# Filler transposes on TensorE around the last row tile, and the final norm's inverse roots on GpSimd

## The edit

Ten filler transposes take the place of TensorE's own wait for the last tile's sum (`turn_h` has the same wait), and eight more stand between `turn_h` and `route`; both sets write PSUM bank 1. In the final norm, ScalarE's square roots (with a table's warm-up ahead of them) and VectorE's mean, reciprocal and Newton step are taken out. GpSimd makes mean, power of -0.5 and Newton step in six linked operations for each group, and VectorE waits for its result.

```diff
-            def keep_warm(n):
+            def keep_warm(n, b=3):
 
                 for _ in range(n):
-                    nc.tensor.transpose(bk(3)[:, 0:P], ident, ident)
+                    nc.tensor.transpose(bk(b)[:, 0:P], ident, ident)
...
-            pe.wait_ge(h_ready, TT)
+            keep_warm(WARM // 4, 1)
             turn_h(TT - 1)
+            keep_warm(WARM // 5, 1)
             route(TT - 1)
             keep_warm(WARM // 2)
             rank(TT - 1)
...
-            fn(spare[:, 3:4], par[:, 0:1], ACT.Sqrt)
-            act.wait_ge(eps_set, 1)
             for n, (a, b) in enumerate(LAST_GROUPS):
                 for i in range(a, b):
                     act.wait_ge(rows_in[i], 32)
                     after(act, last_ss, i)
                     fn(junk2[:], h_all[:, i, :], ACT.Square, accum_out=st[:, 0, i:i + 1]).then_inc(last_ss, 1)
-                act.wait_ge(last_ss, b)
-                fn(st[:, 2, a:b], st[:, 0, a:b], ACT.Sqrt, scale=1.0 / D, bias=st[:, 7, 0:1]).then_inc(rt_ready, 1)
...
-            v.memset(st[:, 7, 0:1], EPS).then_inc(eps_set, 1)
+            v.memset(st[:, 6, 0:TT], -0.5).then_inc(powers_set, 1)
             dve.wait_ge(gfin_in, 16)
 
             for n, (a, b) in enumerate(LAST_GROUPS):
-                dve.wait_ge(last_ss, b)
-                link(mean_sq((a, b)))
-                dve.wait_ge(rt_ready, 4 + TT + n)
-                inverse_root((a, b))
+                dve.wait_ge(scale_ready, n + 1)
                 for i in range(a, b):
                     v.scalar_tensor_tensor(out=o_sb[:, i, :], in0=h_all[:, i, :], scalar=st[:, 3, i:i + 1], in1=gfin[:],
                                            op0=ALU.mult, op1=ALU.mult).then_inc(out_ready, 1)
...
+            pool.wait_ge(powers_set, 1)
+            for n, (a, b) in enumerate(LAST_GROUPS):
+                ms, y, sq, half = (st[:, j, a:b] for j in (1, 3, 4, 5))
+                pool.wait_ge(last_ss, b)
+                link(g.tensor_scalar(ms, st[:, 0, a:b], 1.0 / D, EPS, ALU.mult, ALU.add))
+                link(g.tensor_tensor(y, ms, st[:, 6, a:b], ALU.pow))
+                link(g.tensor_tensor(sq, y, y, ALU.mult))
+                link(g.tensor_tensor(sq, sq, ms, ALU.mult))
+                link(g.tensor_scalar(half, sq, -0.5, 1.5, ALU.mult, ALU.add))
+                g.tensor_tensor(y, y, half, ALU.mult).then_inc(scale_ready, 1)
```

More of the change, by code:

```diff
@@ L305, in build @@
         h_stored = [sem(f"h_stored{i}") for i in range(2)]
-        out_stored, eps_set = sem("out_stored"), sem("eps_set")
+        out_stored, powers_set, scale_ready = sem("out_stored"), sem("powers_set"), sem("scale_ready")
         meta_ready, vrep_ready = sem("meta_ready"), sem("vrep_ready")
```

## The program it belongs to

```python
def _rms_norm(x, g):
    xf = x.astype(jnp.float32)
    y = xf * lax.rsqrt(jnp.mean(xf * xf, axis=-1, keepdims=True) + EPS)
    return (y * g.astype(jnp.float32)).astype(x.dtype)

def _hybrid_layer(h, ...):
    ...
    h = h + mixed @ w_o
    h = h + _hier_moe(_rms_norm(h, ffn_norm_g), w_rg, b_rg, w_re, b_re, w_gate, w_up, w_down)
    return h

def reference(...):
    ...
    y = _rms_norm(h, final_norm_g)
    return y[:, N_PAD + N_META:]
```

## Baseline

| | before |
|---|---|
| median of 3 runs | 892.32 us (890.48 to 893.5) |
| profiled execution, its own time | 889.93 us |
| span of its trace | 888.2 us |
| PE busy | 813.6 us (92%) |
| DVE busy | 442.3 us (50%) |
| ACT busy | 401.0 us (45%) |
| POOL busy | 204.2 us (23%) |
| chain that ended last | PE 79%, DMA 7%, DVE 6%, ACT 4%, issue 2% |

### Profiler output for the unedited kernel

The page is one execution under the profiler, slowest core; times in us unless marked ns, Lnnn a source line. Parts: engine busy times, 40 slices in busy tenths (PEclk is TensorE's granted clock), DMA queues, the critical chain, the costliest instruction groups (busy, mean ns, idle before and its releaser), DMA issues.

```text
span 888.2 us, 14335 instructions
## 1 busy us (share of the span) xinstructions
PE 813.6 (92%) x4125; PEld 676.3 (76%) x4126; DVE 442.3 (50%) x884; ACT 401.0 (45%) x666; POOL 204.2 (23%) x265
## 2 busy tenths in 40 slices
PE   5999999899999999999998999987999999999940
PEld 5899998677787777588876888876777788787820
DVE  5612213433343433235557666567768556658606
ACT  6411112655565555311115343343667566657614
POOL 0126903111011100000000010112344444444220
PEclk9999999999999999999998999989999999999975
DMA  8230111122121121384333523216799998999759
GB/s 321 27 109 27 47 47 48 72 72 95 47 94 71 71 79 63 120 309 142 142 118 113 225 96 120 106 66 208 233 303 351 296 253 249 308 281 319 201 105 369
DMA packets 40816, 140.42 MB, mean 158 GB/s; under 512 B 6208, under 2 KB 6592, under 8 KB 40784
## 3 DMA queue, kind: packets, MB, share of 16 engines
q1 hardware_dynamic: 28096, 100.54, 30.7%
q0 software_dynamic: 8208, 22.70, 12.1%
q10 hardware_dynamic: 4480, 16.78, 5.2%
HBM read 108.88 MB, written 35.31 MB: 162 GB/s over the span
## 4 chain that ended last, share of the span: by engine, by line
PE 79%; DMA 7%; DVE 6%; ACT 4%; issue 2%; ACTq 0%; DVEq 0%; SPq 0%; POOLq 0%; POOL 0%
PE bank L451 14%; PE bank L452 14%; PE bank L453 14%; PE bank L728 6%; PE bank L730 5%; PE bank L729 5%; PE bank L645 4%; PE bank L647 3%; PE bank L646 3%; DMA ew_raw<-w_gu 3%; DMA acc_scratch<-y_sb,dest_s 2%; PE bank L545 2%; PE bank L664 2%; PE bank L720 2%; ACT ew_hi L992 1%
## 5 line engine op out<-in xcount | busy, mean ns | idle before, releaser
L451 PE MATMUL bank<-u_hi,w_hi 128*128 128x512 f32 (+2 forms) x496 | 181.3, 366 | 3.1 <-ACT sig L903 2.7
L452 PE MATMUL bank<-u_lo,w_hi 128*128 128x512 f32 (+2 forms) x496 | 178.4, 360 | 0.0
L453 PE MATMUL bank<-u_hi,w_lo 128*128 128x512 f32 (+2 forms) x496 | 177.4, 358 | 0.0
L1437 DVE TENSOR_TENSOR ew_lo<-ew_raw,ew_hi 128x1024 f32 (+1 forms) x96 | 112.5, 1222 | 42.4 <-ACT ew_hi L992 41.1
L992 ACT ACTIVATE ew_hi<-ew_raw 128x1024 f32 (+1 forms) x96 | 95.8, 1055 | 41.0 <-PE bank L730 28.6
L1107 DVE TENSOR_TENSOR w_lo<-raw,w_hi 128x1024 fp32r<-128x1024 f32 x34 | 48.4, 1423 | 112.1 <-ACT w_hi L809 112.1
L451 PEld LDWEIGHTS bank<-u_hi,w_hi 128*128 128x128 f32 x496 | 93.2, 188 | 14.3 <-issue 4.0
L453 PEld LDWEIGHTS bank<-u_hi,w_lo 128*128 128x128 f32 x496 | 93.3, 188 | 11.0
L452 PEld LDWEIGHTS bank<-u_lo,w_hi 128*128 128x128 f32 x496 | 93.3, 188 | 9.9
L728 PE MATMUL bank<-ew_hi,x_hi 128*128 x192 | 77.2, 402 | 2.5 <-DVE x_lo L1449 2.0
L730 PE MATMUL bank<-ew_hi,x_lo 128*128 x192 | 74.9, 390 | 0.0
(11 more groups left out here) (252 smaller groups left out, 1522.9 us busy)
## 6 DMA issues: line engine op xcount, KB each, us to landing
ew_raw<-w_gu SPq DMA_DIRECT2D x64, 512.0 KB, 6.9
raw<-w_seq SPq DMA_DIRECT2D x34, 512.0 KB, 3.3
ew_raw<-w_d SPq DMA_DIRECT2D x32, 512.0 KB, 7.4
sig_scratch<-sig ACTq DMA_DIRECT2D x16, 512.0 KB, 2.6
sig<-sig_scratch ACTq DMA_DIRECT2D x8, 1024.0 KB, 5.1
acc_scratch<-h SPq DMA_DIRECT2D x9, 512.0 KB, 2.6
u_scratch<-u SPq DMA_DIRECT2D x9, 512.0 KB, 2.9
x_in<-x SPq DMA_DIRECT2D x8, 512.0 KB, 7.5
```

Of the source, the lines that this page charges most:

```text
L451: mm(dst, wh, hi[:, cols], start=first, stop=False)
L452: mm(dst, wh, lo[:, cols], start=False, stop=False)
L453: return mm(dst, wl, hi[:, cols], start=False, stop=last_)
L1437: v.tensor_tensor(w[1], ew_raw[:, c, :], w[0].bitcast(F32), ALU.subtract).then_inc(ew_lo_ready, 1)
```

## A guess before measuring

One chain was taken to set the time at the last tile's routing, and full DMA engines in the final norm: 892.3 - 1.5 (fillers) - 0.2 (norm) = 890.6 us, range 888.0 to 893.0 us.

## On the chip

The kernel now needs 0.55% more time.

| | before | after |
|---|---|---|
| median | 893.2 us (10 runs, 890.48 to 895.02) | 895.82 us (10 runs, 894.03 to 902.03) |
| ratio to before, 95% interval | | 1.0055 (1.0034 to 1.0075) |
| span of the profiled execution | 888.2 us | 892.5 us |
| PE busy, share of the span | 813.6 us (92%) | 815.3 us (91%) |
| DVE busy | 442.3 us (50%) | 438.7 us (49%) |

The kernel became slower by 0.55%. The runs of one kernel lie 5 to 8 us apart, so the medians alone (2.6 us apart) say little; the interval of the ratio is 3.0 to 6.7 us, and the spans of the two traces differ by 4.3 us. VectorE and ScalarE lost work, as the change meant, but GpSimd is busy for 17 us more. Its thirty operations in the norm take 14.5 us, where thirty of 0.19 us would be 5.7 us.

A forecast was written before the change was run, and what follows sets the result against it.

The forecast's parts named there:

- GpSimd's six operations at about 0.19 us each, 2 us for each group of tiles, running beside VectorE's products and off the path: Final norm: six GpSimd operations of about 0.19 us plus signals, about 2 us, replace about 1 us of VectorE steps per group.
- a slow power operation: Final norm, on GpSimd: would point to slower, like the falling clock; no size of its own, slower in all had 0.11.
- the DMA engines are full in the norm, so an earlier last product is worth little: Final norm: last product about 1.5 us earlier, but DMA engines full at 1.03 of their time, so only 0.2 us counted.
- the fillers, 1.5 us: Last tile's routing: fillers close TensorE's idle times; router product gains 1.72 us, starts about 0.25 us later, net 1.5 us.
- The strongest way to slower, a clock that falls across the first expert: First expert's transposes and products: 4 us of work at half clock cost 4 us, giving 894.8 us; slower in all 0.11.

## Review

### Why the prediction was wrong

It forecast 890.6 us, slightly faster than the kernel before. The changed kernel took 895.82 us against 893.2, a ratio of 1.0055 (1.0034 to 1.0075).

**The main cause.** The inverse roots on GpSimd cost 5 us in the final norm, where the forecast counted a gain of 0.2 us: from its first load to the end of the span it took 29.15 us instead of 24.1. With only this part of the change the kernel took 896.7 us against 891.81, ratio 1.0065 (1.0041 to 1.009); with only the fillers 889.68 us, ratio 0.9974 (0.9949 to 1.0000). The 5 us are two losses. Some 3.5 us arise up to VectorE's last product, mainly because its products and GpSimd's operations could not run together: a scaling of 0.19 us took 1.28 us and a power of 0.7 us took 1.61 us while VectorE multiplied, so a round of two tiles took 4.17 us against 3.38 before. With the gain vector, the products' second SBUF operand, copied to PSUM and nothing else changed, the same operations took 0.19 and 0.69 us during the products and the last product ended 5.6 us earlier. That kernel took 888.88 us against 891.81 for the kernel before, ratio 0.9987 (0.996 to 1.0013): the loss was gone. Another 1.6 us arise behind the last product, because GpSimd now works until 885.93 us and the program ends 6.6 us after its last operation.

**Step that failed: GpSimd's six operations at about 0.19 us each, 2 us for each group of tiles, running beside VectorE's products and off the path.** The eight tiles go in groups of 1, 2, 2, 2 and 1. The 0.19 us came from an addition that ran while VectorE was idle. The first group's chain, which met no product, took 1.95 us, so the sum of 2 us was right for an idle VectorE. It was not off the path even there: VectorE waits for it, and the first product began 1.06 us later in the norm than before. From the third group on the chain took 4.0 to 4.1 us. The chain and the products form a ring: the end of one group's chain starts VectorE's product, and in the same moment frees GpSimd for the next group, so that its first two operations meet the product every time.

SBUF — State Buffer of the Trainium skill, section "Who interferes with whom", has this as a rule: a VectorE instruction with two SBUF inputs contends with a GpSimd instruction that reads SBUF, since its second input comes through the shared read interface, and one with at most one SBUF input, outside the modes that use two ports, does not. The traces agree in both halves: 1.28 and 1.61 us with two SBUF inputs, 0.19 and 0.69 with one.

**Rival that was named and only touched: a slow power operation.** Its own time is 0.59 us for one column and 0.7 us for two, against 0.19 us for an addition or a multiplication. With a multiplication in its place the norm took 26.8 us, 2.4 less than with the power and still 2.7 more than in the kernel before. That multiplication took 1.12 us while VectorE multiplied. With the power kept and the gain in PSUM VectorE ran its last seven products without a pause, so the power costs time in those rounds only because it is held until the product is done.

**A term that was left out: the end of the program.** The sum took it that the span ends with the stores. From the end of the last product to the end of the span it took 3.67 us before and 5.25 after. Three more products ahead of the last one, which let the last store start on idle DMA engines, gave 3.0 us, so it was not the store. One addition of 0.18 us on GpSimd after the last product of the kernel before gave 6.83 us, 6.57 of them behind the addition, and that kernel took 895.39 us against 890.27, ratio 1.0052 (1.0027 to 1.0077). What GpSimd does in those 6.6 us is not seen in any trace here and stays open.

**Step that held: the DMA engines are full in the norm, so an earlier last product is worth little.** With the gain in PSUM the last product ended 2.1 us earlier than before, but the span only 0.85 us; the last store landed 0.2 us before the end in both. The other direction was missed: full engines do not hide a slower VectorE, and in the changed kernel their share fell to 0.61 between 882 and 886 us.

**Step that was right in mechanism, too large in size: the fillers, 1.5 us.** The fillers keep TensorE busy around the last tile's transposes. The granted clock from 588 to 592 us rose from 0.50 to 1.00, that is from 1.2 to 2.4 GHz, the router product fell from 3.57 to 1.93 us, and the fillers delayed nothing: it started 3.2 us after the start of VectorE's sum of the last tile in both kernels, where the forecast took off 0.25 us for it. VectorE's choice of experts then began 1.67 us earlier, but fell under GpSimd's memset of the gather's rows, where one TENSOR_SCALAR took 0.71 us instead of 0.23. The ranking started 1.2 us earlier, and the first expert's product kept that.

**The strongest way to slower, a clock that falls across the first expert, did not happen.** It was priced at 894.8 us; that this is near the measured 895.82 is a coincidence. The clock fell later than before, from 596 to 600 us to a mean of 0.60, but on small work. The transposes of the first gathered rows took 1.97 us in the changed kernel and 1.09 with the fillers alone, and the first expert's product began 24.9 and 25.1 us after the start of the last tile's sum, against 26.1 before.

### What to carry to other kernels

Before small operations go from VectorE to GpSimd, look at what VectorE runs meanwhile: if it reads two operands from SBUF, price each GpSimd operation that reads SBUF as the rest of that instruction, or put one operand into PSUM (here 5.9 us of the norm's 29.15). A chain that takes turns with the engine that it feeds can meet this in every round, as it did in the last three here. Look also for the engine whose last operation moves towards the end of the program: for GpSimd 6.6 us stood behind it here, so what ends late should not be there.

### What the runs showed of the hardware

- In five kernels with a late operation on GpSimd the span ended 6.56 to 6.63 us after that operation; in the one with the gain in PSUM the stores, which landed 0.2 us before the end, would have given nearly the same end. Where GpSimd had stopped some 28 us earlier, nothing of this shows.
- A GpSimd operation that meets a product of VectorE on two SBUF operands waits for its end, but the products lose nothing: two took 2.48 us with and without it.
- It seems to go the other way too: a TENSOR_SCALAR of VectorE that met GpSimd's memset, which only writes, took 0.71 us instead of 0.23 and ended with the memset, in the changed kernel and with the fillers alone. The operations with two inputs just before it met the same memset and took what they took in the kernel before (0.24 and 0.22 us). No run took the memset away, so this is read from the times alone.
